# A decoder step on one core: the second mixer's new values projected with the tokens stationary and 512 weight columns moving

## The chip, the cores and the metric

The kernel runs on one core of a Trainium2 chip. The metric is the device time of one execution in microseconds (us). The core has TensorE (PE, matrix products into PSUM), VectorE (DVE), ScalarE (ACT), GpSimd (POOL) and SyncE (SP), each with its own program, which meet at semaphores.

## What is computed

One step of a decoder layer for 320 tokens: 256 of a prompt and 64 new ones of 8 sequences. Cut to what matters here:

```python
h = jnp.einsum('bsd,de->bse', x, w_in)                 # 2048 -> 8448 columns
qa, ka, va, qb, kb, vb, ga, gb = jnp.split(h, _col_splits(), axis=-1)
qb = rope(...); kb = rope(...); vb = vb.reshape(N, S, 3, 8, 64)   # second mixer: 3 groups of 8 heads
o_a = windowed attention of (qa, ka, va); o_b = dilated attention of (qb, kb, vb), 3 groups merged
mix = (sigmoid(ga) * (o_a @ w_branch_a) + sigmoid(gb) * (o_b @ w_branch_b)) @ w_out
h = layer_norm(ALPHA * x + mix); y = layer_norm(ALPHA * h + relu(h @ w_ff1 + b1)**2 @ w_ff2 + b2)
```

The new keys and values are also outputs. `vb`, the second mixer's new values, are 1536 columns of `h`.

## The kernel before

Every weight matrix passes TensorE in groups of 256 output columns. A group is four chunks of 512 input rows; SP loads a chunk (512 KB) into a ring of four slots `raw`, ScalarE rounds it into `whi` (`split`, L414), VectorE subtracts to get the rest, `wlo` (L670). The tokens are kept in the same way as `xhi` and `xlo`, features on partitions. In `chunk` (L954 to L963) TensorE makes, for each of 4 row tiles and 2 column tiles, three matmuls: `whi` by `xhi` (L960), `whi` by `xlo` (L961), `wlo` by `xhi` (L962). The 128x128 weight tile is stationary and the 320 tokens move; a group is 96 matmuls into one of two PSUM tensors, `psM[0]` or `psM[1]`, by the parity of the group. Its result has features on partitions and tokens along the row.

`projections` runs groups 0 to 22 in one written-out order on all engines: 0 to 9 the queries, 10 the first mixer's keys and values, 11 to 16 the second mixer's keys (`G_K` = 11), 17 to 22 its values (`G_V` = 17). Then come 16 gate groups (`G_G` = 23) with the attention woven between their chunks, the two branch projections, `w_out`, a layer norm, the feed-forward part and a second layer norm.

For a query or key group ScalarE first splits the next group's four chunks, waits for the group's last matmul, copies it with rotated halves to `rot` (L471, four copies), and VectorE forms the rotary product. For a value group ScalarE copies the result to `tT` (L480). Keys and values are needed with tokens on partitions: one group later TensorE turns `tT` by six transposes into `psT` (`turn`, L980), and ScalarE copies the turned tiles to a staging tensor or to `vnat`, the values for the attention (`turn_out`, L428 and L429), and issues two stores each to a scratch in DRAM (L432, L433). POOL waits for all of these stores (`kv_stored`) before it writes the key and value outputs from the scratch and loads the first cached keys.

`gate_bank(0)` is `psM[1]`: gate group 0 follows group 22, which lies in `psM[0]`, and waits at `pe.wait_ge(evac[1], E_BR // 2)` for the other tensor, group 21's.

Of the kernel before, what the change touches and what calls it, by code (L numbers as in the profile page):

```python
# [27 lines left out]
P = 128  # L28
# [5 lines left out]
GW = 256  # L34
# [14 lines left out]
def program(nc, a, o):  # L49

    ctx = ExitStack()
    with ctx:
# [3 lines left out]
        def sem(name):  # L56
            return ctx.enter_context(nc.semaphore(name))
# [6 lines left out]
        def overlay(*sets):  # L64

            made, base = [], []
            for k, tensors in enumerate(sets):
# [22 lines left out]
        (tT, rot, kst, vst, rope), (S, PT, QbS, QaS, kvbuf, vnewb, kca), (gt, xres, t1, t2, lnrow) = overlay(  # L90
            [("tT", [P, 2, 2, NTOK], F32), ("rot", [P, 2, NTOK], F32), ("kst", [P, 2, 3, GW], F32),
             ("vst", [P, 2, GW], F32), ("rope", [P, 2, NTOK], F32)],
            [("S", [P, 3, 768], F32), ("PT", [P, 2, 768], F32), ("QbS", [P, 3 * 512 + 32], F32), ("QaS", [P, P], F32),
             ("kvbuf", [P, 4 * CK * KN], F32), ("vnewb", [NG * DT, 512], F32), ("kca", [P, KN], F32)],
            [("gt", [P, 4, 2, NTOK], F32), ("xres", [P, 2, 2, NTOK], F32), ("t1", [P, 2, NTOK], F32),
# [42 lines left out]
        rot_ready, rope_a, rope_b = sem("rot_ready"), sem("rope_a"), sem("rope_b")  # L138
        kcopy = sem("kcopy")
        turned, turned_out = sem("turned"), sem("turned_out")  # L140
        kv_stored = [sem("kv_stored0"), sem("kv_stored1")]
        gate_stored = [sem("gate_stored0"), sem("gate_stored1")]
        gate_evac = sem("gate_evac")
# [21 lines left out]

        G_QB, G_KVA, G_K, G_V, G_G, G_BR, G_WO, G_FF = 4, 10, 11, 17, 23, 39, 55, 63
        E_BR, E_WO, E_FF = G_BR - NGATE, G_WO - NGATE, G_FF - NGATE
        C_BR = 4 * G_BR  # L170
        C_WO = C_BR + 24
        C_FF = C_WO + 32
# [7 lines left out]
        def projections(eng, step):  # L180

            step(0, 0, 0, "q", None)
            step(1, 0, 1, "q", None)
            with eng.Fori(0, 4) as i:
                for c in range(2, 4):
                    step(i * 2 + c, i, c, "q", None)
            step(10, 0, 10, "kva", None)
            step(11, 0, 11, "k", "kva")  # L190
            with eng.Fori(0, 2) as i:
                for c in range(12, 14):
                    step(i * 2 + c, i, c, "k", "k")
            step(16, 0, 16, "k", "k")
            step(17, 0, 17, "v", "k")
            with eng.Fori(0, 2) as i:
                for c in range(18, 20):
                    step(i * 2 + c, i, c, "v", "v")
            step(22, 0, 22, "v", "v")

        def gate_bank(n):

# [37 lines left out]
        def _(sp):  # L240
# [23 lines left out]
            with sp.Fori(0, 12) as i:  # L264
                load_group(i * 4 + 4 * G_K, w_in, 0, i * GW + C_K)
            with sp.Fori(0, 16) as i:
                load_group(i * 4 + 4 * G_G, w_in, 0, i * GW + C_GATE)
            with sp.Fori(0, 2) as i:
# [14 lines left out]
        def _(pool):  # L283
# [13 lines left out]
            kcopy_step(16, 0, 16, "k", None)  # L297


            pool.wait_ge(kv_stored[0], 16 * 14)  # L300
            pool.wait_ge(kv_stored[1], 16 * 14)
# [75 lines left out]
            load_x(0, 0)  # L377
            load_x(1, 1)
            with pool.Fori(0, 3) as i:
                pool.wait_ge(evac[1], i + ((E_WO + 1) // 2))  # L380
# [27 lines left out]
        def _(act):  # L408
# [12 lines left out]
            def turn_out(g, i, c, kind):  # L421

                par = c % 2
                act.wait_ge(turned, g - 9)
                ps = psTf[:, 0:768].rearrange("p (c n) -> p c n", c=3)

                def move(prompt, sample, scol, n):
                    act.activation(prompt, ps[:, 0:2, scol:scol + n], ACT.Copy)  # L428
                    return act.activation(sample, ps[0:64, 2, scol:scol + n], ACT.Copy)  # L429

                def store(prompt, sample, dcol, n, done=kv_stored[par]):
                    act.dma_start(kvn_d[0:256, bass.ds(dcol, n)].rearrange("(c p) n -> p c n", p=P), prompt).then_inc(done, 16)  # L432
                    act.dma_start(kvn_d[256:NTOK, bass.ds(dcol, n)], sample).then_inc(done, 16)  # L433

                if kind == "kva":
                    k_to = kst[:, par, 0:2, 0:P], kst[0:64, par, 2, 0:P]
                    v_to = vnat[:, 0:2, 0:P], vst[0:64, par, 0:P]
                    move(*k_to, 0, P)
                    move(*v_to, P, P).then_inc(turned_out, 1)
                    act.wait_ge(turned_out, 1)  # L440
                    store(*k_to, 0, P)
                    store(*v_to, KVW, P, kv_stored[1])
                elif kind == "k":

# [5 lines left out]
                else:  # L450

                    act.wait_ge(kv_stored[par], i * 32 + {17: 128, 18: 128, 21: 192, 22: 192}[c])
                    v_to = vnat[:, 0:2, bass.ds((g - G_V) * GW + P, GW)], vst[0:64, par, 0:GW]
                    move(*v_to, 0, GW).then_inc(turned_out, 1)
                    act.wait_ge(turned_out, g - 9)
                    store(*v_to, (g - G_V) * GW + (KVW + P), GW)

            def step(g, i, c, kind, turn):
                par = c % 2
# [4 lines left out]
                if kind in ("q", "k", "kva"):  # L464
                    n = 1 if kind == "kva" else 2
                    if c > 0:

                        act.wait_ge(evac[1 - par], i + ((c - 1) // 2 + 1))

                    for q in range(4):  # L470
                        last = act.activation(rot[32 * q:32 * q + 32, 0:n], ps[32 * (q ^ 1):32 * (q ^ 1) + 32, 0:n, 0:NTOK],  # L471
                                              ACT.Copy)
                    if kind == "kva":
                        last = act.activation(tT[:, par, 1], ps[:, 1, 0:NTOK], ACT.Copy)
                    last.then_inc(rot_ready, 1)
                else:
                    act.wait_ge(turned, g - 11)
                    if c <= 18:
                        act.wait_ge(kcopy, 7 if c == 18 else 6)
                    act.activation(tT[:, par], ps[:, :, 0:NTOK], ACT.Copy).then_inc(evac[par], 1)  # L480
# [74 lines left out]
            def step(n, k, at):  # L555

                if n < 2 or n == NGATE - 1:
                    split(G_G + n + 1, k)
                    if n == 0 and k == 3:
                        sigmoids(0)  # L560
                        store_gates(0)
                        turn_out(G_G - 1, 0, G_G - 1, "v")
                    return
                if k == 0:
                    sigmoids(n - 1)
# [98 lines left out]
        def _(dve):  # L664
# [33 lines left out]

            def stage_first():

                dve.wait_ge(turned_out, 13)
                dve.wait_ge(kcopy, 7)
                dve.wait_ge(kv_stored[0], 16 * 14)
                dve.wait_ge(kv_stored[1], 16 * 14)

                dve.memset(QbS[:], 0.0)
                dve.memset(QaS[:], 0.0).then_inc(zeroed, 1)
# [3 lines left out]
            def step(g, i, c, kind, turn):  # L711
                par, h = c % 2, i + c // 2
                for j in range(4):
                    split(g + 1, j)
                if kind == "v":
                    return
                n = 1 if kind == "kva" else 2
                dst = {"q": lambda: qT[:, bass.ds(g * 2, 2)],
                       "k": lambda: tT[:, par], "kva": lambda: tT[:, par, 0:1]}[kind]()
# [19 lines left out]
                    last.then_inc(kcopy, 1)  # L739

            projections(dve, step)


            def front(j, k, U):
# [207 lines left out]
        def _(pe):  # L952
# [42 lines left out]

            projections(pe, step)


            def unit_scores(j, k, U):
                kind, e, qb = UNITS[k]  # L1000
# [42 lines left out]
            def unit_values(j, k, U):  # L1043
# [3 lines left out]
                    pe.wait_ge(vb_in, 64 * (2 * j + e + 1))  # L1047
                if kind == "SA":
                    pe.wait_ge(va_in, 32 * (2 * j + e + 1))
                pe.wait_ge(pT_out, U + 1)  # L1050
                wait(pe, o_out, U - 1)
                if kind == "B":
# [34 lines left out]
            def step(n, k, at):  # L1087

                if at is not None:
                    if at(2):  # L1090
                        if at(2)[2] == 0:
                            pe.wait_ge(gate_evac, 2)
                        unit_scores(*at(2))
                    if at(-2) and UNITS[at(-2)[1]][0] == "SB":
                        turn_sums(*at(-2))
# [1 line left out]
                        unit_values(*at(-1))  # L1097
                    if at(0):
                        if at(0)[2] == 0:
                            pe.wait_ge(turned_out, 13)  # L1100
                        turn_probs(*at(0))
                if k == 0 and n == 0:
                    pe.wait_ge(evac[1], E_BR // 2)
                elif k == 0 and n == 1:
                    pe.wait_ge(evac[0], E_BR // 2 + 1)
                elif k == 0 and n == 2:
                    pe.wait_ge(gate_evac, 1)
                elif k == 0 and n == NGATE - 1:
# [14 lines left out]
            with pe.Fori(0, 2) as i:  # L1123
                for q in range(4):
# [7 lines left out]
                    pe.wait_ge(evac[0], i * 4 + (q + E_BR // 2 + 1))  # L1132
# [130 lines left out]
```

## Time and profile before

| | |
|---|---|
| median of 3 runs | 1890.46 us (1890.34 to 1891.09) |
| the profiled execution | 1891.25 us |
| its span, first to last instruction | 1889.7 us |
| mean granted TensorE clock | 0.984 of full |
| stage of the value groups 17 to 22 | about 255.8 to 344.4 us of the span |

The span is the profiled execution without what lies around it, 1.6 us. Busy time is summed per engine; PE is matmuls, PEld the weight loads that overlap them. In a timeline a row has the start, the length, the engine, the line, the operation with its result and operands, and in brackets the idle time ahead of it with what ended it. The starts of matmuls are recorded, their ends are modelled, so the pace is read from the starts.

### The profile page before, as it was taken

The page shows a single profiled execution, that of the slowest core. Times are in us where ns is not written, and L with a number is a line of the kernel's source. Part 1 is how long each engine was busy: PE and PEld are TensorE (multiplying, and loading weights), DVE is VectorE, ACT ScalarE, POOL GpSimd, SP SyncE. Part 2 cuts the span into 40 slices and gives each one's busy share as a digit, 9 for nine tenths or more (in the row PEclk, how much of TensorE's full clock was granted, in tenths as well). Part 3 has the DMA queues.
Part 4 walks back from the last instruction along what each step waited for, and adds up shares of the span by engine and source line. Part 5 has one row for each costly group of instructions (what it writes and reads, how often), then busy time and mean ns, then how long its engine had stood idle before and what let it go on. Part 6 is the DMA issues. An engine that isn't in the chain of part 4 may idle for free.

```text
span 1889.7 us, 33735 instructions
## 1 busy us (share of the span) xinstructions
PE 1826.7 (97%) x12750; PEld 1766.2 (93%) x12750; DVE 911.7 (48%) x1197; ACT 773.2 (41%) x1063; POOL 103.7 (5%) x208
## 2 busy tenths in 40 slices
PE   7999999999999999999599999999999999999993
PEld 7999999988888889999499999999999999999992
DVE  5555543365555545644664444444444444444444
ACT  5444543455555553332344332443234332343322
POOL 0000000101111111100000000000000000000000
PEclk9999999999999999999799999999999999999996
DMA  8555565676666656655347576666667666666631
GB/s 258 145 155 149 158 176 162 201 271 236 213 211 247 203 200 208 214 170 172 102 159 240 181 239 206 216 207 213 222 199 236 209 216 205 214 211 210 220 102 56
DMA packets 270911, 369.04 MB, mean 195 GB/s; under 512 B 11921, under 2 KB 264529, under 8 KB 267905
## 3 DMA queue, kind: packets, MB, share of 16 engines
q1 hardware_dynamic: 250368, 249.17, 43.5%
q0 software_dynamic: 9088, 106.90, 14.5%
q10 hardware_dynamic: 11392, 12.13, 1.9%
q8 instruction: 41, 0.67, 0.2%
q14 instruction: 22, 0.17, 0.0%
HBM read 356.02 MB, written 70.71 MB: 226 GB/s over the span
## 4 chain that ended last, share of the span: by engine, by line
PE 95%; DVE 3%; ACT 1%; DMA 0%; issue 0%; DVEq 0%; SPq 0%; ACTq 0%
PE psM L960 29%; PE psM L961 29%; PE psM L962 29%; PE psM L1008 1%; PE psO L1055 1%; PE psT L1034 1%; PE psM L1021 1%; PE psO L1068 1%; DVE s_r L885 1%; DVE s_r L894 1%; PE psT L980 0%; PE psO L1070 0%; PE psO L1065 0%; PE psM L1012 0%; PE psT L1149 0%; PE psO L1083 0%
## 5 line engine op out<-in xcount | busy, mean ns | idle before, releaser
L670 DVE TENSOR_TENSOR s_wlo<-s_raw,s_whi 128x1024 fp32r<-128x1024 f32 x468 | 573.7, 1227 | 730.7 <-ACT s_whi L414 725.5
L414 ACT ACTIVATE s_whi<-s_raw 128x1024 fp32r<-128x1024 f32 x468 | 495.1, 1058 | 900.0 <-PE psM L962 876.4
L960 PE MATMUL psM<-s_xhi,s_whi 128*128 128x320 f32 x1248 | 392.2, 314 | 10.6 <-DVE s_xlo L675 9.9
L961 PE MATMUL psM<-s_xlo,s_whi 128*128 128x320 f32 x1248 | 386.7, 310 | 0.0
L962 PE MATMUL psM<-s_xhi,s_wlo 128*128 128x320 f32 x1248 | 386.7, 310 | 0.0
L960 PE MATMUL psM<-s_hhi,s_whi 128*128 128x320 f32 x1024 | 317.8, 310 | 9.0 <-DVE s_hlo L880 8.7
L961 PE MATMUL psM<-s_hlo,s_whi 128*128 128x320 f32 x1024 | 317.5, 310 | 0.0
L962 PE MATMUL psM<-s_hhi,s_wlo 128*128 128x320 f32 x1024 | 317.4, 310 | 0.0
L962 PE MATMUL psM<-s_uhi,s_wlo 128*128 128x320 f32 x1024 | 316.4, 309 | 0.0
L961 PE MATMUL psM<-s_ulo,s_whi 128*128 128x320 f32 x1024 | 316.4, 309 | 0.0
L960 PE MATMUL psM<-s_uhi,s_whi 128*128 128x320 f32 x1024 | 316.4, 309 | 0.0
L960 PEld LDWEIGHTS psM<-s_xhi,s_whi 128*128 128x128 f32 x1248 | 235.5, 189 | 11.7 <-DVE s_xlo L675 9.9
L961 PEld LDWEIGHTS psM<-s_xlo,s_whi 128*128 128x128 f32 x1248 | 235.5, 189 | 0.0
L962 PEld LDWEIGHTS psM<-s_xhi,s_wlo 128*128 128x128 f32 x1248 | 235.2, 188 | 0.0
L960 PEld LDWEIGHTS psM<-s_hhi,s_whi 128*128 128x128 f32 x1024 | 193.2, 189 | 10.2 <-issue 9.6
L961 PEld LDWEIGHTS psM<-s_hlo,s_whi 128*128 128x128 f32 x1024 | 193.2, 189 | 0.0
L962 PEld LDWEIGHTS psM<-s_hhi,s_wlo 128*128 128x128 f32 x1024 | 193.2, 189 | 0.0
L961 PEld LDWEIGHTS psM<-s_ulo,s_whi 128*128 128x128 f32 x1024 | 192.2, 188 | 0.0
L960 PEld LDWEIGHTS psM<-s_uhi,s_whi 128*128 128x128 f32 x1024 | 192.2, 188 | 0.0
L962 PEld LDWEIGHTS psM<-s_uhi,s_wlo 128*128 128x128 f32 x1024 | 192.2, 188 | 0.0
L960 PE MATMUL psM<-s_mhi,s_whi 128*128 128x320 f32 x256 | 79.2, 309 | 0.0
L961 PE MATMUL psM<-s_mlo,s_whi 128*128 128x320 f32 x256 | 79.1, 309 | 0.0
(160 smaller groups left out, 1593.0 us busy)
## 6 DMA issues: line engine op xcount, KB each, us to landing
s_raw<-in_w_ff_dram SPq DMA_DIRECT2D x256, 512.0 KB, 3.7
s_raw<-in_w_in_dram SPq DMA_DIRECT2D x156, 512.0 KB, 4.1
s_kvbuf<-in_kT_b_dram POOLq DMA_DIRECT2D x8, 2448.0 KB, 9.1
s_kvbuf<-in_v_b_dram POOLq DMA_DIRECT2D x8, 2304.0 KB, 8.3
s_raw<-in_w_out_dram SPq DMA_DIRECT2D x32, 512.0 KB, 3.5
out_b_s_dram<-in_cache_b_kv_dram POOLq DMA_DIRECT2D x16, 1008.0 KB, 6.1
s_raw<-in_w_branch_a_dram SPq DMA_DIRECT2D x16, 512.0 KB, 3.5
gates_scratch<-s_gstage ACTq DMA_DIRECT2D x16, 320.0 KB, 3.3
```

What stands on the lines that cost most here:

```text
L414: act.activation(whi[:, slot], raw[:, slot], ACT.Copy).then_inc(hi_done, 1)
L670: dve.tensor_tensor(wlo[:, slot], raw[:, slot], whi[:, slot].bitcast(F32), ALU.subtract).then_inc(lo_done, 1)
L885: dve.tensor_tensor(part[p], part[p], psT[:, 0:1, 0:NTOK].broadcast_to([P, 4, NTOK]), ALU.subtract).then_inc(centred, 1)
L894: dve.tensor_tensor(part[p], part[p], lnrow[:, 0:1].broadcast_to([P, 4, NTOK]), ALU.mult).then_inc(scaled, 1)
L960: pe.matmul(out, wh, hi[:, t0 + k], start=first and k == 0, stop=False)
L961: pe.matmul(out, wh, lo[:, t0 + k], start=False, stop=False)
L962: mm = pe.matmul(out, wl, hi[:, t0 + k], start=False, stop=last and k == KT - 1)
L1008: mm = pe.matmul(ps[:, g, 0:nk], qTb[64 * e:64 * e + 64, 4 * g + j, qs], kTb[64 * e:64 * e + 64, 4 * g + j, 0:nk], start=True, stop=True)
L1021: mm = pe.matmul(ps[32 * c:32 * c + 32, g, 0:KN], Qb[:, g, pr, 32 * c:32 * c + 32], kcache[:, pr, 4 * g - 3 + c], start=pr == 0, stop=pr == 3)
L1034: mm = pe.transpose(psTf[:, t * P:t * P + P], Sp[:, t * P:t * P + P], ident[:])
L1055: mm = pe.matmul(out[64 * e:64 * e + 64, 0:P], vnat[:, kb, P + 512 * g + P * j + 64 * e:P + 512 * g + P * j + 64 * e + 64], PTk[:, t * P:t ...
L1068: pe.matmul(out[32 * c:32 * c + 32], PTk[:, P * g + 32 * c:P * g + 32 * c + 32], vcache[:, 4 * g - 3 + c], start=False, stop=False, skip_g ...
```

## The change

The value groups 17 to 22 become three blocks of 512 output columns. In a block the tokens are stationary and 512 weight columns move, so the result has tokens on partitions at once. A chunk is now 256 input rows by 512 columns, still 512 KB in a slot of the ring, eight to a block. For each 128-row tile TensorE makes three matmuls for each of the two 128-token tiles of the prompt (into `psM[v_bank(n)]`) and two for the 64 new tokens: for these a new tensor `xs` holds `xhi` and `xlo` side by side as one stationary tile of 128 columns, which is multiplied with `whi` and `wlo` into `psO`; its lower 64 partitions are added to the upper ones by VectorE. ScalarE copies a block straight from PSUM to `vnat` and `vst`; the copies to `tT`, the transposes and the copies of the turned values are left out for these groups. Group 16's turning moves from behind group 17 into block 0. Semaphore counts and the positions of the stores follow. The core of the diff:

```diff
+        NV = 3
+        E_BR = G_V + NV
         ...
-            step(17, 0, 17, "v", "k")
-            with eng.Fori(0, 2) as i:
-                for c in range(18, 20):
-                    step(i * 2 + c, i, c, "v", "v")
-            step(22, 0, 22, "v", "v")
+        def v_bank(n):
+            return (G_V + n) % 2
@@ SP @@
+            with sp.Fori(0, NV) as i:
+                for j in range(8):
+                    c = i * 8 + (4 * G_V + j)
+                    sp.wait_ge(lo_done, c - (RING - 1))
+                    src = w_in[2 * P * j:2 * P * j + 2 * P, bass.ds(i * (2 * GW) + (C_K + 6 * GW), 2 * GW)]
+                    sp.dma_start(raw[:, j % RING].rearrange("p (t a) n -> p t (a n)", a=2),
+                                 src.rearrange("(t p) n -> p t n", p=P)).then_inc(loaded[j % RING], 16)
@@ ScalarE @@
+            def v_block(n):
+                par = v_bank(n)
+                for half in range(2):
+                    for j in range(4):
+                        split(G_V + 2 * n + half + 1, j)
+                    if n == 0 and half == 0:
+                        turn_out(G_V - 1, 0, G_V - 1, "k")
+                act.wait_ge(chunk_done, 4 * G_V + 8 * n + 8)
+                if n == 2:
+                    act.wait_ge(kv_stored[0], KV_STORED[0])
+                    act.wait_ge(kv_stored[1], KV_STORED[1] - 32)
+                cols = slice(P + 512 * n, P + 512 * n + 512)
+                act.activation(vnat[:, 0:2, cols], psM[par][:, :, :], ACT.Copy).then_inc(evac[par], 1)
+                act.activation(vst[0:64, n % 2], psO[64:P, n % 2], ACT.Copy).then_inc(v_moved, 1)
+            def v_store(n):
+                act.wait_ge(evac[v_bank(n)], (G_V + n) // 2 + 1)
+                act.wait_ge(v_added, n + 1)
+                done, col = kv_stored[v_bank(n)], KVW + P + 512 * n
                ...
             projections(act, step)
+            act.wait_ge(x_lo, 4)
+            act.activation(xs[:, :, 0:64], xhi[:, :, SEQ:NTOK].bitcast(F32), ACT.Copy)
+            act.activation(xs[:, :, 64:P], xlo[:, :, SEQ:NTOK].bitcast(F32), ACT.Copy).then_inc(xs_ready, 1)
+            for n in range(NV):
+                v_block(n)
+                if n < NV - 1:
+                    v_store(n)
@@ ScalarE, gate group 0 @@
+                    if n == 0 and k == 0:
+                        v_store(NV - 1)
-                        turn_out(G_G - 1, 0, G_G - 1, "v")
@@ VectorE @@
+            for n in range(NV):
+                for half in range(2):
+                    for j in range(4):
+                        split(G_V + 2 * n + half + 1, j)
+                dve.wait_ge(v_moved, n + 1)
+                dve.tensor_tensor(vst[0:64, n % 2], vst[0:64, n % 2], psO[0:64, n % 2], ALU.add).then_inc(v_added, 1)
@@ TensorE @@
             projections(pe, step)
+            for n in range(NV):
+                pe.wait_ge(evac[v_bank(n)], (G_V + n) // 2)
+                wait(pe, v_added, n - 1)
+                if n == 0:
+                    pe.wait_ge(xs_ready, 1)
+                for j in range(8):
+                    pe.wait_ge(lo_done, 4 * G_V + 8 * n + j + 1)
+                    wh, wl = (w[:, j % RING].rearrange("p (t a) n -> p t (a n)", a=2) for w in (whi, wlo))
+                    for k in range(2):
+                        kt = 2 * j + k
+                        start, stop = kt == 0, kt == 15
+                        for t in range(2):
+                            out, tok = psM[v_bank(n)][:, t], slice(P * t, P * t + P)
+                            pe.matmul(out, xhi[:, kt, tok], wh[:, k], start=start, stop=False)
+                            pe.matmul(out, xlo[:, kt, tok], wh[:, k], start=False, stop=False)
+                            pe.matmul(out, xhi[:, kt, tok], wl[:, k], start=False, stop=stop)
+                        both = xs[:, kt]
+                        pe.matmul(psO[:, n % 2], both, wh[:, k], start=start, stop=False)
+                        mm = pe.matmul(psO[:, n % 2], both, wl[:, k], start=False, stop=stop)
+                    mm.then_inc(chunk_done, 1)
+                    if n == 0 and j == 3:
+                        turn(G_V - 1, 0, G_V - 1)
@@ TensorE, gate groups @@
                 if k == 0 and n == 0:
                     pe.wait_ge(evac[1], E_BR // 2)
                 elif k == 0 and n == 1:
-                    pe.wait_ge(evac[0], E_BR // 2 + 1)
+                    pe.wait_ge(evac[0], (E_BR + 1) // 2)
-                if n == 0 and k == 3:
-                    turn(G_G - 1, 0, G_G - 1)
```

`split(q, slot)` on ScalarE waits for `chunk_done` at `q * 4 + slot - 3`. With `E_BR` = 20 gate group 0 waits for `evac[1]` at 10; the key groups bring it to 8, blocks 0 and 2 to 10.

## Rows read from the trace of the kernel before

**Rows 1.** The page, busy time, share of the span and instructions by engine.

```profile
PE 1826.7 (97%) x12750; PEld 1766.2 (93%) x12750; DVE 911.7 (48%) x1197; ACT 773.2 (41%) x1063; POOL 103.7 (5%) x208
```

**Rows 2.** The page, chain that ended last, shares by engine.

```profile
PE 95%; DVE 3%; ACT 1%; DMA 0%; issue 0%; DVEq 0%; SPq 0%; ACTq 0%
```

**Rows 3.** Waits of TensorE, whole run: waiting line, releaser, us in total, times, longest.

```profile
PE psT L1149 <- DVE s_gt L876: 13.7, 4, 5.6
PE psM L960 <- DVE s_xlo L675: 9.9, 1, 9.9
...
PE psM L960 <- ACT s_gstage L548: 0.7, 1, 0.7
```

**Rows 4.** Chain of waits from 240 to 365 us: start, us, what.

```profile
255.38 0.66 PE psT L980 x6
...
343.78 0.66 PE psT L980 x6
```

**Rows 5.** Waits of ScalarE from 255 to 345 us.

```profile
ACT s_whi L414 <- PE psM L962: 54.0, 24, 2.5
```

**Rows 6.** Timeline of TensorE at the end of group 16.

```profile
255.07 0.31 PE L962 MATMUL psM<-s_xhi,s_wlo 128*128 128x320 f32 x1
...
255.79 0.39 PE L960 MATMUL psM<-s_xhi,s_whi 128*128 128x320 f32 x1
```

**Rows 7.** Timeline of TensorE in the first layer norm and behind it.

```profile
922.75 1.64 PE L1145 MATMUL psT<-s_lnrow,s_onesD 128*128 128x320 f32 x4 [4.14 <-DVE s_lnrow L854]
...
945.31 0.63 PE L960 MATMUL psM<-s_hhi,s_whi 128*128 128x320 f32 x1 [8.67 <-DVE s_hlo L880]
...
946.01 0.47 PE L962 MATMUL psM<-s_hhi,s_wlo 128*128 128x320 f32 x1
...
950.54 0.47 PE L961 MATMUL psM<-s_hlo,s_whi 128*128 128x320 f32 x1
```

**Rows 8.** Stretches: length, busy time of PE, PEld, DVE, ACT, POOL, granted clock, DMA.

```profile
255.79:344.44 88.65, 88.65 (x617) 88.63 (x615) 32.03 (x27) 36.00 (x46) 0.72 (x1) 1.00 0.57 165
945.31:950.97 5.66, 5.66 (x21) 5.66 (x22) 5.66 (x8) 3.98 (x5) 0.00 (x0) 0.50 0.00 0
950.97:960.00 9.03, 9.03 (x64) 9.03 (x63) 7.60 (x19) 5.29 (x6) 0.00 (x0) 1.00 0.00 0
...
1852.10:1865.70 13.60, 6.74 (x12) 2.44 (x10) 10.59 (x12) 5.08 (x4) 0.00 (x0) 0.50 0.00 0
```

**Rows 9.** Timeline of TensorE in the attention, matmuls of one unit.

```profile
401.08 1.09 PE L1017 MATMUL psM<-s_kvbuf,s_QbS 128*128 128x136 f32 x8
```

**Rows 10.** TensorE's groups by line and form: count, busy us, mean ns, idle before.

```profile
L1017 PE MATMUL psM<-s_kvbuf,s_QbS 128*128 128x136 f32 x64 | 8.7, 278 | 0.0
...
L1017 PEld LDWEIGHTS psM<-s_kvbuf,s_QbS 128*128 128x128 f32 x64 | 8.2, 189 | 0.0
```

**Rows 11.** Timelines of ScalarE behind group 16, and of VectorE.

```profile
255.48 1.06 ACT L414 ACTIVATE s_whi<-s_raw 128x1024 fp32r<-128x1024 f32 x1 [2.46 <-PE psM L962]
256.56 2.82 ACT L471 ACTIVATE s_rot<-psM 32x640 f32<-32x640 f32 x4
...
261.33 1.06 ACT L414 ACTIVATE s_whi<-s_raw 128x1024 fp32r<-128x1024 f32 x1 [1.07 <-issue]
...
256.57 1.23 DVE L670 TENSOR_TENSOR s_wlo<-s_raw,s_whi 128x1024 fp32r<-128x1024 f32 x1 [2.29 <-ACT s_whi L414]
...
943.48 1.49 DVE L880 TENSOR_TENSOR s_hlo<-s_r,s_hhi 128x1280 fp32r<-128x1280 f32 x1 [0.33 <-ACT s_hhi L626]
```

**Rows 12.** ScalarE's groups by line and form, as rows 10.

```profile
L419 ACT ACTIVATE s_xhi<-s_xraw 128x1280 fp32r<-128x1280 f32 x4 | 5.1, 1271 | 3.0 <-DMA s_xraw<-in_xT_dram 3.0
...
L508 ACT ACTIVATE s_PT<-psT 128x768 f32<-128x768 f32 x8 | 6.5, 811 | 3.7 <-PE psT L1034 3.7
...
L518 ACT ACTIVATE s_PT<-psO 128x512 f32<-128x512 f32 x8 | 4.8, 597 | 33.0 <-PE psO L1070 33.0
```

**Rows 13.** Timeline of TensorE in the second layer norm.

```profile
1851.60 0.99 PE L1145 MATMUL psT<-s_lnrow,s_onesD 128*128 128x320 f32 x2 [1.77 <-DVE s_lnrow L854]
```

More of the change, by code:

```diff
@@ L88, in program @@
         )
-        (tT, rot, kst, vst, rope), (S, PT, QbS, QaS, kvbuf, vnewb, kca), (gt, xres, t1, t2, lnrow) = overlay(
+        (tT, rot, kst, vst, rope, xs), (S, PT, QbS, QaS, kvbuf, vnewb, kca), (gt, xres, t1, t2, lnrow) = overlay(
             [("tT", [P, 2, 2, NTOK], F32), ("rot", [P, 2, NTOK], F32), ("kst", [P, 2, 3, GW], F32),
-             ("vst", [P, 2, GW], F32), ("rope", [P, 2, NTOK], F32)],
+             ("vst", [P, 2, 2 * GW], F32), ("rope", [P, 2, NTOK], F32),
+             ("xs", [P, 16, P], F32R)],
             [("S", [P, 3, 768], F32), ("PT", [P, 2, 768], F32), ("QbS", [P, 3 * 512 + 32], F32), ("QaS", [P, P], F32),
@@ L140, in program @@
         turned, turned_out = sem("turned"), sem("turned_out")
+        v_moved, v_added = sem("v_moved"), sem("v_added")
+        xs_ready = sem("xs_ready")
         kv_stored = [sem("kv_stored0"), sem("kv_stored1")]
@@ L164, in program @@
         u_done, u_hi, u_lo = sem("u_done"), sem("u_hi"), sem("u_lo")
+        KV_STORED = (16 * 10, 16 * 12)
         G_QB, G_KVA, G_K, G_V, G_G, G_BR, G_WO, G_FF = 4, 10, 11, 17, 23, 39, 55, 63
-        E_BR, E_WO, E_FF = G_BR - NGATE, G_WO - NGATE, G_FF - NGATE
+        NV = 3
+        E_BR = G_V + NV
+        E_WO, E_FF = E_BR + 16, E_BR + 24
         C_BR = 4 * G_BR
@@ L263, in _ @@
             load_group(4 * G_KVA, w_in, 0, C_KVA)
-            with sp.Fori(0, 12) as i:
+            with sp.Fori(0, 6) as i:
                 load_group(i * 4 + 4 * G_K, w_in, 0, i * GW + C_K)
+            with sp.Fori(0, NV) as i:
[5 more added lines that the diff above has]
+                                 src.rearrange("(t p) n -> p t n", p=P)).then_inc(loaded[j % RING], 16)
             with sp.Fori(0, 16) as i:
@@ L297, in _ @@
             kcopy_step(16, 0, 16, "k", None)
-            pool.wait_ge(kv_stored[0], 16 * 14)
-            pool.wait_ge(kv_stored[1], 16 * 14)
+            pool.wait_ge(kv_stored[0], KV_STORED[0])
+            pool.wait_ge(kv_stored[1], KV_STORED[1])
             kv_rows = kvn_d.rearrange("t (s c) -> t s c", s=2)
@@ L379, in _ @@
             with pool.Fori(0, 3) as i:
-                pool.wait_ge(evac[1], i + ((E_WO + 1) // 2))
+                pool.wait_ge(evac[1], i + (E_WO // 2 + 1))
                 pool.wait_ge(pv, 4 * NU)
@@ L449, in turn_out @@
                     store(*k_to, (g - G_K) * GW + P, GW)
[L450 to L456, printed above, removed]
             def step(g, i, c, kind, turn):
@@ L463, in step @@
                 ps = psM[par]
[L464 to L480, printed above, removed]
+                n = 1 if kind == "kva" else 2
@@ L481, in step @@
+                if c > 0:
+                    act.wait_ge(evac[1 - par], i + ((c - 1) // 2 + 1))
+                for q in range(4):
+                    last = act.activation(rot[32 * q:32 * q + 32, 0:n], ps[32 * (q ^ 1):32 * (q ^ 1) + 32, 0:n, 0:NTOK],
+                                          ACT.Copy)
+                if kind == "kva":
+                    last = act.activation(tT[:, par, 1], ps[:, 1, 0:NTOK], ACT.Copy)
+                last.then_inc(rot_ready, 1)
                 if turn:
@@ new lines, in v_store @@
+            def v_store(n):
+                act.wait_ge(evac[v_bank(n)], (G_V + n) // 2 + 1)
+                act.wait_ge(v_added, n + 1)
+                done, col = kv_stored[v_bank(n)], KVW + P + 512 * n
+                act.dma_start(kvn_d[0:256, col:col + 512].rearrange("(c p) n -> p c n", p=P), vnat[:, 0:2, P + 512 * n:P + 512 * n + 512]
+                              ).then_inc(done, 16)
+                act.dma_start(kvn_d[256:NTOK, col:col + 512], vst[0:64, n % 2]).then_inc(done, 16)
@@ L699, in stage_first @@
             def stage_first():
-                dve.wait_ge(turned_out, 13)
+                dve.wait_ge(turned_out, 7)
                 dve.wait_ge(kcopy, 7)
-                dve.wait_ge(kv_stored[0], 16 * 14)
-                dve.wait_ge(kv_stored[1], 16 * 14)
+                dve.wait_ge(kv_stored[0], KV_STORED[0])
+                dve.wait_ge(kv_stored[1], KV_STORED[1])
                 dve.memset(QbS[:], 0.0)
@@ L714, in step @@
                     split(g + 1, j)
-                if kind == "v":
-                    return
                 n = 1 if kind == "kva" else 2
@@ L1049, in unit_values @@
                     pe.wait_ge(va_in, 32 * (2 * j + e + 1))
+                if U == 0:
+                    pe.wait_ge(v_added, NV)
                 pe.wait_ge(pT_out, U + 1)
@@ L1092, in step @@
                             pe.wait_ge(gate_evac, 2)
+                            pe.wait_ge(kcopy, 7)
                         unit_scores(*at(2))
@@ L1099, in step @@
                         if at(0)[2] == 0:
-                            pe.wait_ge(turned_out, 13)
+                            pe.wait_ge(turned_out, 7)
                         turn_probs(*at(0))
@@ L1131, in _ @@
                     pe.wait_ge(gate_evac, NGATE)
-                    pe.wait_ge(evac[0], i * 4 + (q + E_BR // 2 + 1))
+                    pe.wait_ge(evac[0], i * 4 + (q + (E_BR + 1) // 2))
                     pe.wait_ge(o_lo, 3)
```

## The prediction

> **What bounds the kernel now.** I read the page first: TensorE's matmul row is busy for 97% of the span, VectorE and ScalarE for under half of it [rows 1], and the chain of work that ended last lies 95% on TensorE [rows 2]. The reader should see that only time on TensorE counts, and that work elsewhere counts only where TensorE waits for it. The waits of TensorE over the whole run come next [rows 3]: all the long ones are at the start (9.9 us) and in the two layer norms, none in the stage of the new values. Then I followed the chain through that stage [rows 4]: nothing but the three matmul lines and the six transposes of L980, a set of six every 14.73 us. In the stage ScalarE waits for TensorE 24 times and never for a DMA [rows 5]. So groups 17 to 22 have no slack on TensorE: whatever the change takes off TensorE there is gained, and every wait that it puts in front of TensorE is paid in full.
>
> **Matmuls and transposes.** From 255.38 to 343.78 are six periods, 88.40 us, 14.73 each; a set of transposes takes 0.66 of one [rows 4], so 96 matmuls take 14.07 us, 146.6 ns each. Stage and last transposes (group 22's, in the first gate group) are 6 x 96 x 146.6 ns + 7 sets; one of these, group 16's, stays and moves into block 0, so what goes is 84.4 + 6 x 0.66 = 88.4 us.
>
> In its place stand 3 blocks x 16 k-tiles x 8 = 384 matmuls of 512 moving columns, 196,608 columns against 184,320. No row shows this operation (TensorE's two-term split operands) with any width but 320. At the lower granted clock the same 320-column matmul starts every 266.5 ns (17 starts from 946.01 to 950.54) [rows 7], one column per cycle of 1.2 GHz, so at 2.4 GHz the columns alone are 133.3 ns and 13.3 ns come on top. Lower end: the 13.3 disappears under a longer stream, 512 columns in 213.3 ns, 384 of them 81.9 us. Upper end: it grows with the columns, 146.6 x 512/320 = 234.6 ns, 90.1 us. I take it as fixed per instruction, 226.6 ns, 87.0 us, because an instruction with the same weight tile and other widths exists: eight matmuls of 136 columns (fp32, two passes, L1017) last 1.09 us together and 0.278 us each, so seven intervals fill 0.81 us [rows 9, 10], 116 ns against 113.3 for 136 columns at one per cycle of 1.2 GHz, so what an instruction adds there is 3 ns and not a tenth. The sum for this part is 87.0 - 88.4 = -1.4 us, between -6.5 and +1.7.
>
> The trace thus has 13.3 ns over the columns. The Trainium skill (TensorE: Matmul & The Clock Gate, Back-to-back issue gap) gives an isolated gap of N/2.4 + 2.5 ns, 135.8 ns for 320 columns; this trace's 146.6 disagrees with it by 10.8 ns. By it the 384 matmuls would take an estimated 82.9 us, and the whole forecast would be some 4 us lower, inside the range.
>
> **The first wait.** Block 0 begins with a wait for xs_ready, and the two copies that set it stand in ScalarE's program behind all of `projections`. In the trace TensorE finishes group 16 and a set of transposes and starts the next matmul at 255.79 [rows 6]. ScalarE at that time has just started its own work on group 16: split of the last chunk at 255.48, four rotation copies to 259.38, the two copies of group 15's turned keys, two DMA issues, and only at 261.33 the next activation [rows 11]. That slot now gets the two copies of 128x1024 elements; the split of that size takes 1.06 us [rows 11], so they end at 263.45. From the end of a producing operation to the consumer I see 0.03 us (256.54 to VectorE's 256.57) [rows 11] and 0.34 us (VectorE's 943.48 + 1.49 to TensorE's 945.31) [rows 7, 11]. TensorE restarts between 263.5 and 263.8: 7.8 us lost, 7.7 to 8.0. The copies read 64-column pieces; if they cost as much as the 1280-column copy, 1.27 us [rows 12], it is 8.2. Queued behind the waiting instruction are all of block 0's matmuls and group 16's transposes; nothing hides it, since group 17's four chunks are split already and VectorE and ScalarE wait for TensorE.
>
> **The clock after it.** After the first layer norm, which held TensorE idle for 4.14 us and longer [rows 7], the granted clock was 0.50; TensorE resumed at 945.31 and full clock came 5.66 us later [rows 7, 8]. Even the 1.77 us of idle in the second layer norm was followed by a granted clock of 0.50 from 1852.10 on [rows 8, 13]. 7.8 us is longer than either, so I expect block 0 to begin at the lower level. A 512-column matmul then takes 426.7 ns for 226.6, so 5.66 us of it lose 5.66 x (1 - 226.6/426.7) = 2.65 us. Half of that time or 1.2 times as much gives 1.3 to 3.2.
>
> **The second wait.** Gate group 0 accumulates in psM[1], and after the change so does block 2 (`v_bank(2)` is 1); before, group 22 lay in psM[0]. TensorE's wait for evac[1] at 10 is therefore the copy of block 2 itself. ScalarE must first split chunk 3 of group 23, which waits for the last matmul of block 2, and only then copies psM[1] to vnat. From the start of the last matmul to that split 0.41 us passed (255.07 to 255.48) [rows 6, 11], 0.49 with 512 columns; the split is 1.06; the copy of 1024 columns from PSUM, from 0.597 for 512 and 0.811 for 768 [rows 12], is 1.02; the restart 0.03 to 0.34. That is 2.6 to 2.9 us after the last start, where 0.23 is normal: 2.5 us lost, 2.4 to 2.7. Behind it are all of gate group 0 and the attention.
>
> 2.5 us is more than the 1.77 us which the lower clock followed in the second layer norm [rows 13], so I count a fall here too, of unknown length: between nothing and the 5.66 us of the other restart, at 1 - 146.6/266.7 = 0.45 per us, 0 to 2.5; I take the middle, 1.3.
>
> **What costs nothing.** ScalarE loses six staging copies of tT, twelve of turned values and half of the stores, and gains three copies from psM, three from psO and the two above; in the stage it is busy 36.0 of 88.65 us [rows 8], and apart from the two places nobody on the chain waits for it. VectorE's three adds wait for v_moved with the next splits queued behind them, but three chunks of 3.6 us are split ahead at that point; without that cover each would cost its own length, under the 1.23 us of a split, which is twice as wide [rows 11]. The weights come in 24 transfers of 512 KB as before, in longer rows; ScalarE waits for TensorE there, not for a DMA [rows 5], so they stay hidden. The value stores go out earlier, so POOL's twelve output transfers and key loads behind kv_stored start earlier; TensorE's only wait in the attention is 0.7 us behind a gate [rows 3]. Block 1 and 2's own waits (evac, v_added) are for work finished a block earlier.
>
> **Sum.** -1.4 + 7.8 + 2.65 + 2.5 + 1.3 = +12.9 us. The profiled execution took 1891.25 us, its span 1889.7 with 1.6 around it; the median of the runs is 0.8 lower, 1890.46. Against the median: 1903.4 us. All low ends: -6.5 + 7.7 + 1.3 + 2.4 + 0 = +4.9, 1895.4. All high ends: 1.7 + 8.2 + 3.2 + 2.7 + 2.5 = +18.3, 1908.8. That all ends fall together is unlikely, so 1896.0 to 1908.5.
>
> **Rivals.** (1) The columns stream without the extra 13.3 ns: 81.9 us instead of 87.0, 1898.3. For it: at the lower clock the 320 columns show no extra at all [rows 7]. Against: it is there in every matmul at the higher clock.
>
> (2) The extra is a tenth of the columns: 1906.5. The one width in the trace can't exclude it.
>
> (3) Faster: the pace of 146.6 ns is that of the weight load, not of the columns, and 512 columns fit under it. For it: the weight-load row is busy 93% [rows 1], and the load of a 128x128 tile is recorded as 189 ns, longer than the pace [rows 10]. Then 384 x 146.6 ns = 56.3 us, -32.1; with the waits, and 3.7 us for the first clock fall (5.66 x (1 - 146.6/426.7)), -16.8: 1873.7. It decides from about 193 ns per matmul downwards (88.4 - 14.3 = 74.1 us for 384). Against: equally large weight tiles are loaded every 116 ns in L1017 [rows 9, 10], and the pace follows the columns at the lower clock [rows 7]; it needs 2.66 columns per ns. The Trainium skill (same page and section) has a sustained 131 ns for 512 columns; 146.6 ns for 320 in this trace speaks against it.
>
> (4) The first wait doesn't open, because xs is ready in time: then 7.8 and 2.65 fall away, 1892.9. That needs the copies ahead of the rotation copies in ScalarE's order, and the diff has them behind.
>
> **Chances.** Forecast 0.62, (1) 0.17, (2) 0.12, (3) 0.04, (4) 0.05. 0.2% is 3.8 us, about what a measurement of this kernel can tell from no change. Slower: forecast, (1), (2) = 0.91; same: (4) = 0.05; faster: (3) = 0.04.
>
> **What the profile after would show.** 384 matmuls of 128x512 into psM and psO whose starts lie 227 ns apart (213: rival 1; 235: rival 2; below 193: rival 3), no L480 copy, one set of turns between block 0's chunks 3 and 4; a wait of TensorE for xs of 7.8 us near 256, followed by starts 427 ns apart; a wait of 2.5 us for vnat at the first gate group, with or without a clock of 0.50 behind it. I am wrong if TensorE's waits of the run grow by less than 5 us, or if other waits appear in the blocks.

## The result: 1903.74 us, and the profile after

The changed kernel takes 1903.74 us (median of 4 runs, 1902.70 to 1904.26) against 1890.67 of the kernel before (1890.34 to 1891.09): 1.0068 times as long, 95% interval 1.0051 to 1.0086. The forecast was 1903.4. The profiled execution shown here took 1904.26 us with a span of 1902.6.

The page after, first busy time by engine, then the shares of the chain that ended last. Where before [rows 1, 2] TensorE held 95% of the chain it now holds 93. Of the 12.9 us that the span has grown by, 2.3 are busy time of TensorE (1826.7 to 1829.0) and 10.6 are time in which it doesn't work.

```profile
PE 1829.0 (96%) x12522; PEld 1752.7 (92%) x12522; DVE 912.5 (48%) x1200; ACT 772.2 (41%) x1053; POOL 100.7 (5%) x208
...
PE 93%; DVE 3%; DMA 1%; ACT 1%; issue 1%; DVEq 0%; SPq 0%; ACTq 0%
```

The waits of TensorE, between the start of the value stage and the first attention units (240 to 420 us): waiting line, what released it, us in total, times, longest. Before, this stretch had one wait, 0.7 us [rows 3].

```profile
PE psM L1047 <- issue: 7.4, 1, 7.4
PE psM L995 <- ACT s_vnat L495: 2.3, 1, 2.3
PE psM L995 <- ACT s_gstage L577: 1.0, 1, 1.0
PE psM L1067 <- ACT s_gstage L577: 0.9, 1, 0.9
```

The first is the wait for xs, though the profile names no releaser for it ("issue"); the timelines give it. TensorE (PE) at the end of group 16, at the return of the clock and at the end of block 2, and ScalarE (ACT) with the copies that each wait is for:

```profile
254.87 0.81 PE L1015 MATMUL psT<-s_ident,s_tT 128*128 128x128 f32 x6
263.05 0.76 PE L1047 MATMUL psM<-s_whi,s_xhi 128*128 128x512 f32 x1 [7.37 <-issue]
...
264.04 0.63 PE L1049 MATMUL psM<-s_wlo,s_xhi 128*128 128x512 f32 x1
264.47 0.63 PE L1047 MATMUL psM<-s_whi,s_xhi 128*128 128x512 f32 x1
...
350.33 0.39 PE L1048 MATMUL psM<-s_whi,s_xlo 128*128 128x512 f32 x1
...
352.82 0.39 PE L1052 MATMUL psO<-s_wlo,s_xs 128*128 128x512 f32 x1
355.46 0.42 PE L995 MATMUL psM<-s_xhi,s_whi 128*128 128x320 f32 x1 [2.25 <-ACT s_vnat L495]
```

```profile
260.95 1.06 ACT L508 ACTIVATE s_xs<-s_xhi 128x1024 fp32r<-128x1024 f32 x1 [1.05 <-issue]
261.92 1.04 ACT L509 ACTIVATE s_xs<-s_xlo 128x1024 fp32r<-128x1024 f32 x1
...
353.31 1.06 ACT L426 ACTIVATE s_whi<-s_raw 128x1024 fp32r<-128x1024 f32 x1 [2.56 <-PE psO L1052]
354.39 1.02 ACT L495 ACTIVATE s_vnat<-psM 128x1024 f32<-128x1024 f32 x1
```

The reader should see: the copies into xs end at 262.96 and TensorE starts at 263.05; block 2's copy ends at 355.41, behind a split, and the first gate matmul starts at 355.46. The twelve starts from 350.33 to 352.82 are 226 ns apart.

The granted clock in these stretches (length, busy time of PE, PEld, DVE, ACT, POOL, granted clock, DMA share, GB/s) shows 4.60 us at the lower level behind the first wait and 3.42 us from 0.93 us behind the second:

```profile
263.05:267.65 4.60, 4.60 (x11) 3.63 (x12) 0.00 (x0) 0.00 (x0) 0.00 (x0) 0.50 0.00 0
267.65:352.82 85.17, 85.17 (x380) 70.52 (x379) 29.55 (x25) 28.27 (x29) 0.00 (x0) 1.00 0.53 155
355.46:356.39 0.93, 0.93 (x6) 0.93 (x7) 0.49 (x2) 0.57 (x1) 0.00 (x0) 1.00 0.00 0
356.39:359.81 3.42, 3.42 (x15) 3.42 (x14) 0.35 (x1) 0.00 (x0) 0.00 (x0) 0.50 0.50 153
359.81:366.00 6.19, 6.19 (x44) 6.19 (x43) 1.74 (x2) 2.12 (x2) 1.11 (x2) 1.00 0.52 164
```

One thing was not in the forecast: the 0.9 us at L1067, the scores of the first attention unit, and the 1.0 in place of 0.7 at the next gate (gate group 3, whose first matmul starts at 405.13, before at 391.65):

```profile
405.13 0.41 PE L995 MATMUL psM<-s_xhi,s_whi 128*128 128x320 f32 x1 [0.99 <-ACT s_gstage L577]
```

```profile
391.65 0.41 PE L960 MATMUL psM<-s_xhi,s_whi 128*128 128x320 f32 x1 [0.69 <-ACT s_gstage L548]
```

From the start of gate group 0 to that of gate group 3 ScalarE now waits 11.1 us for the DMAs that load weight chunks (355.46 to 405.13, first line below). In the kernel before it waited 1.5 us in the same stretch (344.19 to 391.65, second line):

```profile
ACT s_whi L426 <- DMA s_raw<-in_w_in_dram: 11.1, 2, 7.9
```

```profile
ACT s_whi L414 <- DMA s_raw<-in_w_in_dram: 1.5, 1, 1.5
```

And POOL's first output transfer starts at 364.89, 0.9 us behind chunk 93 (chunks counted from 0), where in the kernel before it started at 367.25, 1.4 us behind chunk 97: four chunks earlier, seen from the gate groups (the timelines of POOL, first after, then before):

```profile
364.89 0.70 POOL L318 DMA_DIRECT2D out_a_p_dram<-kv_scratch  x1 [102.47 <-DMA kv_scratch<-s_vst]
```

```profile
367.25 0.70 POOL L306 DMA_DIRECT2D out_a_p_dram<-kv_scratch  x1 [104.46 <-DMA kv_scratch<-s_vst]
```

### The profile page after: what moved, and what is told of

It is laid out like the page before. It is cut to its first block, busy times and chain, and to the rows that moved or that the text cites. A ratio compares the mean times of both kernels' runs of the same rounds, so it can differ in the third digit from the quotient of the medians.

```text
span 1902.6 us, 33107 instructions
## 1 busy us (share of the span) xinstructions
PE 1829.0 (96%) x12522; PEld 1752.7 (92%) x12522; DVE 912.5 (48%) x1200; ACT 772.2 (41%) x1053; POOL 100.7 (5%) x208
## 4 chain that ended last, share of the span: by engine, by line
PE 93%; DVE 3%; DMA 1%; ACT 1%; issue 1%; DVEq 0%; SPq 0%; ACTq 0%
PE psM L995 27%; PE psM L997 27%; PE psM L996 27%; PE psM L1047 1%; PE psM L1048 1%; PE psM L1049 1%; PE psO L1116 1%; DMA s_raw<-in_w_in_dram 1%; PE psT L1093 1%; PE psM L1067 1%; PE psM L1080 1%; PE psO L1129 1%; DVE s_r L920 1%; PE psO L1052 1%; PE psO L1051 1%
## 5 line engine op out<-in xcount | busy, mean ns | idle before, releaser
L995 PE MATMUL psM<-s_xhi,s_whi 128*128 128x320 f32 x1056 | 332.9, 315 | 13.0 <-DVE s_xlo L705 9.8
L996 PE MATMUL psM<-s_xlo,s_whi 128*128 128x320 f32 x1056 | 328.0, 311 | 0.0
L997 PE MATMUL psM<-s_xhi,s_wlo 128*128 128x320 f32 x1056 | 328.0, 311 | 0.0
L995 PEld LDWEIGHTS psM<-s_xhi,s_whi 128*128 128x128 f32 x1056 | 200.0, 189 | 14.5 <-DVE s_xlo L705 9.8
L996 PEld LDWEIGHTS psM<-s_xlo,s_whi 128*128 128x128 f32 x1056 | 200.1, 189 | 0.0
L997 PEld LDWEIGHTS psM<-s_xhi,s_wlo 128*128 128x128 f32 x1056 | 199.7, 189 | 0.0
L997 PE MATMUL psM<-s_mhi,s_wlo 128*128 128x320 f32 x256 | 79.1, 309 | 0.0
```

Of the source, the lines that this page charges most:

```text
L995: pe.matmul(out, wh, hi[:, t0 + k], start=first and k == 0, stop=False)
L996: pe.matmul(out, wh, lo[:, t0 + k], start=False, stop=False)
L997: mm = pe.matmul(out, wl, hi[:, t0 + k], start=False, stop=last and k == KT - 1)
```

## Experiments

The experiments were measured in three sets, each with its own runs of the kernel before (medians 1890.28 to 1890.31; 1890.67 beside the changed kernel). Ratios are against those; times of different sets differ by up to 0.4 us for that reason alone.

**The wait for xs.** ScalarE's copies into xs move to an earlier step:

```diff
 def step(g, i, c, kind, turn):            # ScalarE, projections
     par = c % 2
+    if c == 10:
+        act.wait_ge(x_lo, 4)
+        act.activation(xs[:, :, 0:64], xhi[:, :, SEQ:NTOK].bitcast(F32), ACT.Copy)
+        act.activation(xs[:, :, 64:P], xlo[:, :, SEQ:NTOK].bitcast(F32), ACT.Copy).then_inc(xs_ready, 1)
...
 projections(act, step)
-act.wait_ge(x_lo, 4)
-act.activation(xs[:, :, 0:64], ...)
-act.activation(xs[:, :, 64:P], ...).then_inc(xs_ready, 1)
```

> The changed kernel with one move: ScalarE's two copies into xs stand at the head of its step 10 (the first mixer's keys), some 85 us earlier, so xs_ready is set long before block 0. Theory (the wait for xs, 7.6 us in the trace after, and 4.6 us of lower clock behind it, worth 4.6 x (1 - 226.6/426.7) = 2.2 us, are two thirds of the loss): 1903.7 - 7.6 - 2.2 = 1893.9 us, no clock fall near 263 us, block 0's matmuls 227 ns apart from the first. Rival (the wait is hidden anyway by a later one, or another wait takes its place at block 0, such as the turned keys of group 16): at least 1900. Rival (the lower clock does not come from the wait): 1896.1 us, with starts 427 ns apart at the head of block 0.

Measured: 1894.41 us (median of 10, 1891.04 to 1895.73; 1.0018 times before, 1.0009 to 1.0028). 9.3 us of the 13.1 are gone with one move (8.9 if each is taken against its own kernel before). TensorE's waits from 240 to 420 us no longer have the one for xs; the granted clock of the stretch 255 to 270 us is 1.00. The other waits are there, the one for the scores longer. Behind the second wait, which is as long as in the changed kernel (2.64 us from start to start), the clock stays full this time:

```profile
PE psM L1068 <- ACT s_gstage L578: 2.3, 1, 2.3
PE psM L996 <- ACT s_vnat L499: 2.3, 1, 2.3
```

```profile
344.61:356.00 11.39, 11.39 (x77) 11.39 (x78) 3.29 (x4) 3.16 (x4) 3.49 (x6) 1.00 0.61 171
```

**The clock behind it.** The wait stays, but TensorE is kept at work in it:

```diff
 if n == 0:
+    for _ in range(48):
+        pe.matmul(psO[:, 0, 0:NTOK], xhi[:, 0, 0:P], xhi[:, 0], start=True, stop=True)
     pe.wait_ge(xs_ready, 1)
```

> The changed kernel with 48 more matmuls of 320 columns into psO ahead of TensorE's wait for xs; their result is overwritten. They fill 48 x 146.6 ns = 7.0 of the 7.6 us. Theory (the lower clock comes from the idle time): block 0 starts when it did, but at full clock: 1903.7 - 2.2 = 1901.5 us. Rival (the clock falls for another reason, or the 427 ns belong to the first matmuls of a block): 1903.7 us, starts 427 ns apart at the head of block 0.

Measured: 1900.75 us (1899.81 to 1901.27; 1.0053, 1.0037 to 1.0068), 3.0 us less than the changed kernel (2.6 against each one's own kernel before) for more work on TensorE. The timeline shows block 0 starting at the same time, 263.06, with starts 226 ns apart (five intervals from 263.86 to 264.99), and the stretch behind it at full clock:

```profile
261.73 1.04 PE L1039 MATMUL psO<-s_xhi 128*128 128x320 f32 x6
263.06 0.50 PE L1049 MATMUL psM<-s_whi,s_xhi 128*128 128x512 f32 x1 [0.29 <-ACT s_xs L509]
...
263.86 0.39 PE L1049 MATMUL psM<-s_whi,s_xhi 128*128 128x512 f32 x1
...
264.99 0.39 PE L1049 MATMUL psM<-s_whi,s_xhi 128*128 128x512 f32 x1
```

```profile
263.05:267.65 4.60, 4.59 (x20) 3.84 (x21) 0.00 (x0) 0.59 (x1) 0.00 (x0) 1.00 0.02 4
350.68:353.32 2.64, 0.39 (x3) 0.00 (x1) 1.07 (x1) 2.11 (x3) 0.00 (x0) 1.00 0.68 199
353.32:366.00 12.68, 12.68 (x86) 12.68 (x87) 3.96 (x5) 3.75 (x4) 4.78 (x9) 1.00 0.61 172
```

So the lower clock came from the idle time: 20 matmuls in the 4.60 us that held 11. Expected were 2.2 us less, measured are 3.0. In the profiled execution the last two rows show one reason: the second wait is there, 2.64 us from start to start as after the change, but no lower clock follows it. Whether that holds for the other three executions isn't shown.

**The second wait.** ScalarE copies block 2 before the split that stood ahead of it:

```diff
-for j in range(4):
+for j in range(3 if (n, half) == (2, 1) else 4):
     split(G_V + 2 * n + half + 1, j)
...
 act.activation(vst[0:64, n % 2], psO[64:P, n % 2], ACT.Copy).then_inc(v_moved, 1)
+if n == 2:
+    split(G_G, 3)
```

> The changed kernel, but ScalarE copies block 2 out of PSUM before it splits chunk 3 of group 23, not after. Theory (TensorE's second wait is a split of 1.06 us and a copy of 1.02 us one behind the other): the wait shrinks from 2.3 to 1.25 us, 1902.6 us if the lower clock behind it stays, 1901.1 us if it goes too. Rival (the wait is for something else, such as the store of block 1 which the copy of block 2 also waits for): 2.3 us as before, 1903.7 us.

Measured: 1901.68 us (1901.37 to 1903.84; 1.0063, 1.0045 to 1.0081), 2.1 us less (1.7 against each one's own kernel before). The wait is 1.1 instead of 2.3 us, and the stretch behind it (354.84 to 366.00) has the full clock. That the shorter wait is the reason for the full clock isn't shown, because the two experiments above have the full clock behind the long wait too:

```profile
PE psM L997 <- ACT s_vnat L495: 1.1, 1, 1.1
```

```profile
353.34:354.84 1.50, 0.39 (x2) 0.00 (x0) 0.00 (x0) 1.05 (x2) 0.00 (x0) 1.00 0.58 131
354.84:366.00 11.16, 11.16 (x76) 11.16 (x77) 4.27 (x4) 3.88 (x5) 2.26 (x4) 1.00 0.63 196
```

With the split (1.06 us) out of the way the wait is 1.14 us shorter, so it was a split and a copy in a row: in the changed kernel 0.49 us from the last start (352.82) to the split (353.31), 1.06 of split, 1.02 of copy, and TensorE starts 0.05 behind it.

**Both waits gone.** As the first experiment, and block 2 takes psT, which is free there:

```diff
+def v_sum(n):
+    return psT if n == 2 else psM[v_bank(n)]
...
-out, tok = psM[v_bank(n)][:, t], slice(P * t, P * t + P)
+out, tok = v_sum(n)[:, t], slice(P * t, P * t + P)
...
-pe.wait_ge(evac[1], E_BR // 2)          # gate group 0
+pe.wait_ge(evac[1], E_BR // 2 - 1)
```

> As early_xs, and block 2 accumulates in psT, which is free there, so that gate group 0 no longer waits for the copy of block 2 out of psM[1]. Theory: the second wait of 2.3 us and 3.4 us of lower clock behind it, worth 3.4 x 0.45 = 1.5 us, go as well: 1890.1 us, TensorE without a gap from block 0 to gate group 2, granted clock at full through the stage. Rival (the copy of block 2, still queued behind a split on ScalarE, delays something else as much): 1892 or more. What is then left over against the kernel before is -1.4 us for matmuls and transposes and +1.3 us that the trace after shows about gate groups 2 and 3.

Measured: 1890.64 us (median of 11, 1889.71 to 1891.85; 1.0001, 0.9992 to 1.0010). The change without its waits is as fast as the kernel before, no faster. What remains, of TensorE's waits from 240 to 420 us:

```profile
PE psM L1074 <- ACT s_gstage L582: 1.3, 1, 1.3
PE psM L1000 <- ACT s_gstage L582: 1.0, 1, 1.0
```

**POOL's earlier start.** The same kernel with POOL held until 98 chunks are done:

```diff
 pool.wait_ge(kv_stored[1], KV_STORED[1])
+pool.wait_ge(chunk_done, 98)
```

> As no_waits, but POOL starts its output transfers and the first key load only when chunk 98 is done, as in the trace before (it starts there 1.4 us behind chunk 97; in the trace after 0.9 us behind chunk 93). Theory A (the 1.3 us about gate groups 2 and 3 come from POOL's transfers, which start four chunks earlier and hold up the weight loads of gate group 2, so that ScalarE's sigmoid of gate group 1 comes late behind a split): 1.0 to 1.3 us less than no_waits, about 1889.0, and no wait of TensorE for a gate above 0.7 us. Theory B (they come from the order of the scores and the gates, whatever POOL does): as no_waits.

Measured: 1889.19 us (median of 11, 1887.14 to 1889.99; 0.9993, 0.9984 to 1.0002), 1.45 us less than without the hold. Both once more, beside each other:

> As no_waits, once more beside no_waits_hold_again on the same chip, for the size of what POOL's start costs: 1890.6 us.

> As no_waits_hold, once more. Theory A: 1.0 to 1.5 us under no_waits_again. Against the kernel before: 1889.2 to 1890.3; by matmuls and transposes alone 1.4 us faster, which is under what the measurement can tell.

Measured: 1890.19 (1889.56 to 1892.02; 0.9999, 0.9990 to 1.0008) and 1889.30 us (1887.19 to 1889.69; 0.9992, 0.9983 to 1.0001), a difference of 0.9. With the hold, TensorE's waits from 240 to 420 us are down to the one that the kernel before has too, and ScalarE's DMA waits from 360 to 395 us fall from 11.5 us without the hold (second fence) to 1.1 with it (third):

```profile
PE psM L1001 <- ACT s_gstage L583: 0.7, 1, 0.7
```

```profile
ACT s_whi L430 <- DMA s_raw<-in_w_in_dram: 11.5, 2, 7.7
```

```profile
ACT s_whi L431 <- DMA s_raw<-in_w_in_dram: 1.1, 1, 1.1
```

The same hold in the changed kernel itself, with its two waits:

> The changed kernel with both of its waits, and POOL held until chunk 98 is done as in no_waits_hold. Theory A (POOL's earlier transfers cost the changed kernel about 1.3 us at gate groups 2 and 3, a term that the prediction counted as nothing): 1902.4 us, and no wait of TensorE for the scores of the first unit (0.9 us in the trace after). Theory B (holding POOL helps only where TensorE is not held up before): 1903.7 us.

Measured: 1902.81 us (1902.25 to 1903.93; 1.0067, 1.0051 to 1.0082). 0.9 us less than the changed kernel is no more than these two sets of runs can tell apart; the trace shows the mechanism. The wait for the scores is gone, the gate's is back at 0.7, and the first matmul of gate group 3 follows that of gate group 0 by 48.36 us (354.78 to 403.14) instead of 49.67. The lower clock behind the second wait is there, as in the changed kernel:

```profile
PE psM L1048 <- issue: 7.3, 1, 7.3
PE psM L996 <- ACT s_vnat L496: 2.3, 1, 2.3
PE psM L996 <- ACT s_gstage L578: 0.7, 1, 0.7
```

```profile
355.40:358.80 3.40, 3.40 (x15) 3.40 (x14) 0.65 (x1) 0.00 (x0) 0.00 (x0) 0.50 0.50 154
```

**The pace by width.** As the first experiment, with fewer moving columns in blocks 1 and 2; the products of the other columns are left out there:

```diff
+def wd(n, kt):
+    return 512 if kt in (0, 15) else 512 >> n
...
-pe.matmul(out, xhi[:, kt, tok], wh[:, k], start=start, stop=False)
+pe.matmul(out, xhi[:, kt, tok], wh[:, k, 0:wd(n, kt)], start=start, stop=False)
```

> As early_xs, but block 1 moves 256 and block 2 128 columns in all matmuls of k-tiles 1 to 14; the other columns' products are left out. It measures the pace of this operation at three widths. If the 13.3 ns over the columns are fixed per instruction: 226.6, 120.0 and 66.6 ns. If they are a tenth of the columns: 234.6, 117.3 and 58.7 ns. If the load of a 128x128 weight tile sets a floor: 512 and 256 columns as fixed, and 128 columns above 66.6 ns, at 106.7 or more if the load runs at one column per cycle of 1.2 GHz.

Measured, by starts of consecutive equal matmuls: 226.6 ns for 512 columns, 120.0 for 256 (five starts from 299.83 to 300.31 below), and 110 to 113 for 128 (307.73 to 308.96, eleven intervals of 112). The stationary tile is 128x128 in all of them. The execution took 1870.03 us.

```profile
299.83 0.28 PE L1054 MATMUL psM<-s_wlo,s_xhi 128*128 128x256 f32 x1
...
300.31 0.28 PE L1056 MATMUL psO<-s_whi,s_xs 128*128 128x256 f32 x1
...
307.73 0.28 PE L1052 MATMUL psM<-s_whi,s_xhi 128*128 128x128 f32 x1
...
308.96 0.28 PE L1052 MATMUL psM<-s_whi,s_xhi 128*128 128x128 f32 x1
```

## Why the prediction was right, point by point

**Matmuls and transposes: -1.4 forecast, -1.3 measured.** The choice of a fixed 13.3 ns per instruction holds at three widths: 512/2.4 + 13.3 = 226.6, 256/2.4 + 13.3 = 120.0, and 320 as before. Rivals (1) and (2), 213.3 and 234.6 ns, are excluded. The choice was right, but the row that it was drawn from doesn't show it. L1017's 116 ns for 136 columns lies near the 110 to 113 ns that 128 columns take with weight tiles of the same size, so its pace can be that floor and not its columns plus 3 ns; and 3 ns isn't 13.3. The fixed term is shown by the three widths; the forecast had one. The clean measure is the kernel with both waits gone and POOL held: from the first matmul behind group 16's work to the first scores matmul TensorE takes 254.21 to 377.36, 123.15 us, where before it took 255.79 [rows 6] to 380.22, 124.43. Its second set gives 123.15 again (255.29 to 378.44). These are the ends, first with the hold, then before:

```profile
254.21 0.48 PE L1055 MATMUL psM<-s_whi,s_xhi 128*128 128x512 f32 x1
...
377.36 0.93 PE L1075 MATMUL psM<-s_kTb,s_qT 64*128 64x128 f32 x6
```

```profile
380.22 0.93 PE L1008 MATMUL psM<-s_kTb,s_qT 64*128 64x128 f32 x6
```

Rival (3), a pace set by the weight load that 512 columns fit under, is excluded: 512 columns take 226.6 ns, not 146.6. There is a floor under narrow matmuls, 110 to 113 ns at 128 columns where 66.6 would follow from the columns, and it lies under the 120.0 of 256 columns. That it is the weight load is likely but not shown, since no run changes the load alone. The Trainium skill (TensorE: Matmul & The Clock Gate, Back-to-back issue gap) has a sustained 131 ns for 512 columns, which this 226.6 contradicts; its isolated gap of N/2.4 + 2.5 ns is 10.8 ns short at 256 and at 512 columns here.

**The first wait: 7.8 forecast, 7.6 measured** (255.44, where the next matmul would have started, to 263.05). ScalarE's order was read rightly, link by link. Two small terms were high: the second copy started 0.97 us behind the first, not 1.06, and TensorE followed the copy's end by 0.09 us.

**The clock behind it: 2.65 forecast, 2.2 from the trace** (4.60 us at the lower level instead of the 5.66 that were carried over, times 0.47; with the same wait it was 5.05 us where the copy goes first and 4.12 with POOL held). The work put into the wait shows that idle time was the cause.

**The second wait: 2.5 forecast, 2.4 measured** (2.64 from start to start, where 0.23 is normal); moving the copy ahead of the split took 1.1 of it.

**The clock behind that: 1.3 forecast, 1.5 in the profiled execution** (3.42 us times 0.45). But the same wait has two outcomes. 2.64 us from start to start, 2.25 of it idle, was followed by the lower clock in the changed kernel, with and without the hold of POOL, and was not in the first two experiments (full clock from 344.61 to 356.00 and from 353.32 to 366.00). The forecast's middle value was a mean over cases that a single execution doesn't take, and that it lies near 1.5 is luck. Nor does the term stand alone: from the first gate matmul to the first scores TensorE takes 37.91 us in the changed kernel (lower clock, 0.9 of waiting for the scores) and 37.75 in the first experiment (full clock, 2.3 of waiting). What the clock gave back there, the wait for the scores took; in the second experiment, also at full clock, that wait is 0.6 and the stretch 36.02.

**What costs nothing: wrong in one item.** The forecast noted that POOL's output transfers and key loads would start earlier and let that count as nothing, because TensorE's only wait in the attention was 0.7 us. It did not ask what the earlier transfers would meet. They meet the weight loads of gate group 2: ScalarE waits 7.9 us for one of them, and the sigmoid of gate group 1 is queued behind that split. That sigmoid empties psM[0], into which the first scores go, so TensorE waits for it. That is 0.9 us at the scores and 0.3 more at the next gate in the profiled execution, and 0.9 to 1.45 us by the two timed pairs of the kernel without waits. Its size varies: in the seven traces without the hold the wait for the scores is 0.6 to 2.3 us, in the three with it there is none. Which of POOL's transfers does it, the outputs or the key load behind them, no run separates. So the step that failed is to put the earlier start at nothing because TensorE hardly waited at the old place; for a transfer that moves, look at what shares its time at the new place.

The terms as measured give -1.3 + 7.6 + 2.2 + 2.4 + 1.5 + 1.2 = 13.6 us against 13.1 between the medians and 13.0 between the profiled executions; the forecast was 12.9. From group 16's last matmul to the start of gate group 3 the two profiled executions differ by 13.8 us (255.07 to 391.65 before, 254.72 to 405.13 after); the rest of the execution is 0.85 shorter after, 0.35 of it ahead of anything that the change touches. That the forecast lies so close is partly luck: the first wait and its clock were put 0.65 us too high, and the missing POOL term is 1.2.

Rival (4), xs in time, is what the first experiment builds: forecast for it 1892.9, measured 1894.4.

No version beat the kernel before by more than its measurement is uncertain. The best, with both waits gone and POOL held, is at 0.9993 and 0.9992 of it, with intervals that reach 1.0002 and 1.0001. The trace has 1.3 us gained in the stage, and the medians lie 1.1 and 1.0 us lower, but that is less than these measurements can tell from nothing.

## What to carry to other kernels

Before a layout change is costed by its instructions, follow each operand that the new form needs back through the in-order engine that makes it: here two copies of 2 us together, at the end of a queue, cost 9.8 us with the clock behind the wait, some seven times the 1.3 that the new form gains, and moved earlier they caused no wait of TensorE at the new place. When accumulators change places, check the parity of what comes next; two stages that meet in the same PSUM tensor turn a copy into a wait. And when an upstream stage gets shorter, transfers released by it start elsewhere; hold them where they were until the trace shows that the new place is free.

## What the runs showed of the hardware

The matmuls of this kernel's split operands cost their columns at 2.4 GHz plus 13.3 ns, at 256, 320 and 512 columns alike (120.0, 146.7 and 226.6 ns); at 128 columns, with a 128x128 stationary tile each, they start 110 to 113 ns apart. At the lower clock the extra isn't there (427 ns for 512 columns, 266.5 for 320). An idle time of 2.25 us on TensorE was followed by the lower clock in two traces (the changed kernel, with and without the hold) and not in two others (xs made early, TensorE kept at work), so its price, 1.5 us, can't be counted as certain. The idle time of 7.3 to 7.4 us was followed by it in all three traces that have it, for 4.1 to 5.05 us.
